# Moving one modulation vector behind the attention, spreading a projection among transposes, folding bias rows into VectorE's sums, and a four-buffer softmax

### What does this kernel compute?

```python
mod = silu(c) @ w_ada + b_ada             # 30 pieces of 512 columns, numbered 0..29
shift, scale, gate = split(mod)
h = rmsnorm(x) * (1 + scale) + shift
q, kv, gates, z = split(h @ w_in)         # "nsa" outputs 0..5; z is outputs 4 and 5
...
o = g_cmp * o_cmp + g_slc * o_slc + g_win * o_win
y = (o * silu(z)) @ w_out
x = x + gate * y
# attention: s = q k^T / sqrt(64) + mask; e = exp(s - max(s)); o = (e / sum(e)) v
```

### What does the change do?

- The load of modulation piece 5 moves from before the first compression weights (`cmp`) to the middle of the loads of the output projection. VectorE sums it after the attention, and TensorE closes it inside the output projection's second half. `ADA_ORDER`, `ready_count` and `summed_count` carry the new order of the pieces.
- The 48 products of the first z projection (`nsa` 4) ran in portions of 24, 8, 8 and 8 after the compressed scores. They now run in portions of 12 and 12 among the transposes of q, then 12, 4, 4 and 4 after the scores.
- The bias of each gate half is no longer added by TensorE through four products with the bias rows. A 2 KB row is loaded into partition 0 of a zeroed tile, and VectorE's first step adds it (multiply and add in place of multiply). The sum over partitions becomes one product of 512 columns in place of eight of 128.
- The attention's masked scores are scaled by -SCALE and reduced with a minimum, so that the reduction is itself the bias of the exponential. The separate VectorE step and its wait go away, ScalarE waits for each item's mask alone, and the masked tiles are four in place of two.

```diff
+ADA_ORDER = (0, 1, 2, 3, 4, 6, 7, 8, 9, 5, *range(10, 30))
+def ready_count(n):
+    return ADA_ORDER.index(n) + 1
+def acc_slot(n):
+    return 2 if n == 5 else n % SUMS
+def is_gate(n):
+    return n % 6 >= 4
...
-    s += [gemm("nsa", 0, w, 0, 512, both), ada(5), first_cmp]
+    s += [gemm("nsa", 0, w, 0, 512, both), first_cmp]
...
-    s += [gemm("nsa_out", j, o, 512 * j, 512, gated) for j in range(2)]
+    order = [(("nsa_out", 0), range(4)), (("nsa_out", 1), range(2)), (("ada", 5), range(4)), (("nsa_out", 1), range(2, 4))]
+    s.append(("beside_more", [key for key, part in order for _ in part],
+              [lots[key][i] for key, part in order for i in part], {("nsa_out", j): gated for j in range(2)}))
...
-            if kk == 0:
+            if kk == 0 and is_gate(n):
+                ins = dve.scalar_tensor_tensor(acc, w, s, gate_bias, ALU.mult, ALU.add)
+            elif kk == 0:
                 ins = dve.tensor_scalar(acc, w, s, None, ALU.mult)
...
-                for c in range(4):
-                    r = 4 * n + c
-                    mm = pe.matmul(bank[6][:, c * P:(c + 1) * P], ones, acc[:, c * P:(c + 1) * P],
-                                   start=True, stop=False)
-                    mm = pe.matmul(bank[6][:, c * P:(c + 1) * P], bias_pick(r), rows[0:120, 2, :],
-                                   start=False, stop=True)
+                mm = pe.matmul(bank[6][:, :], ones, acc, start=True, stop=True)
...
# into_norm (TensorE, output projection's second half)
-            for _ in range(6 * (kc_total - KC) + tile + TURN_BEHIND[0]):
+            for i in range(6 * (kc_total - KC) + tile + TURN_BEHIND[0]):
+                if layer == 0 and i == 8:
+                    ada_sum(pe, 5)
                 next(last)
...
# Attention
-                        dve.wait_ge(self.masked_done, 2 * p + 2)
-                        dve.tensor_scalar(self.bias[:, 2 * p:2 * p + 2, :], self.top[:, 2 * p:2 * p + 2, :], -SCALE, None,
-                                          ALU.mult).then_inc(self.bias_ready, 1)
...
-                mask, m, s = self.items[i][2], self.masked[:, i % 2, :], bank[i % 2]
+                mask, m, s = self.items[i][2], self.masked[i % 4], bank[i % 2]
                 dve.wait_ge(self.scored, i + 1)
-                if i >= 2:
-                    dve.wait_ge(self.exp_done, i - 1)
-                dve.tensor_tensor_reduce(m[:, 0:P], s[:, 0:P], mask[:, P:T], 1.0, NEG, ALU.add, ALU.max,
+                if i >= 4:
+                    dve.wait_ge(self.exp_done, i - 3)
+                dve.tensor_tensor_reduce(m[:, 0:P], s[:, 0:P], mask[:, P:T], -SCALE, -NEG, ALU.add, ALU.min,
                                          self.top[:, i, 0:1])
...
-                        act.wait_ge(self.bias_ready, p + 1)
...
+                act.wait_ge(self.masked_done, i + 1)
+                act.activation(pr[:, 0:P], m[:, 0:P], ACT.Exp, bias=self.top[:, i, 0:1], scale=-1.0,
                                accum_out=self.den[:, i, 0:1])
...
# nsa_dve, after the attention
             stream_ahead("dve", "nsa_out", 0)
-            ada_collect_up_to(10)
+            for kk in range(KC):
+                ada_beside(5, kk)
+            ada_collect_up_to(9)
...
# norm_dve
             stream_to("dve", last[-1])
+            if layer == 0:
+                ada_collect_up_to(10)
             residual_tile_dve(dve, layer, 0)
...
# nsa_pe
-            some(steps, 24)
-            pe.wait_ge(hidden_act, 1)
-            ada_sum(pe, 5)
             for _ in steps:
                 pass
             hidden_parts(1)
+            steps = gemm_steps(pe, "nsa", 4, from_lhs, "norm0", 512)
+            some(steps, 12)
...
             turn_tokens(pe, "qp", plain_rows, range(2, 4))
+            some(steps, 12)
...
             mm.then_inc(cmp_scored, 1)
-            steps = gemm_steps(pe, "nsa", 4, from_lhs, "norm0", 512)
-            some(steps, 24)
+            some(steps, 12)
             pe.wait_ge(cmp_exp, 1)
...
-            some(steps, 8)
+            some(steps, 4)
...
-                    some(steps, 8)
+                    some(steps, 4)
...
# SyncE, before the loads of unit u
+                if u in plan.gate_at:
+                    n = plan.gate_at[u]
+                    layer, c = ada_source(A, n)
+                    earlier = [v for v in plan.gate_at if v < u]
+                    if earlier:
+                        sp.wait_ge(ada_units, plan.units[earlier[-1]][2] + 1)
+                    else:
+                        sp.wait_ge(bias_cleared, 1)
+                    row = (A["ada_b"][0], A["ada_b"][1], A["b_ada_2"][0])[layer].rearrange("(o c) -> o c", o=1)
+                    sp.dma_start(gate_bias[0:1, :], row[:, c:c + 512]).then_inc(landed[u % RING], 16)
```

More of the change, by code:

```diff
@@ L116, with summed_count, ada_source @@
 ADA_ON_PE = (3,)
+ADA_ORDER = (0, 1, 2, 3, 4, 6, 7, 8, 9, 5, *range(10, 30))
[3 more added lines that the diff above has]
+    return 2 if n == 5 else n % SUMS
+def summed_count(n):
+    return sum(a not in ADA_ON_PE for a in ADA_ORDER[:ready_count(n)])
+def is_gate(n):
+    return n % 6 >= 4
+def ada_source(A, n):
+    layer = min(n // 6, 2)
+    return layer, 512 * (n - 6 * layer)
 class Plan:
@@ L129, in __init__ @@
         self.ada_at = {}
+        self.gate_at = {}
         self.slot_total = [0] * RING
@@ L139, in __init__ @@
                 elif kind in ("beside", "beside_more"):
-                    consumer = "ada" if key[i][0] == "ada" else "split"
+                    consumer = "split" if key[i][0] != "ada" else "pe" if key[i][1] in ADA_ON_PE else "ada"
                 slot = len(self.units) % RING
+                if consumer == "ada":
+                    n = key[i][1] if kind in ("beside", "beside_more") else key[i] if kind == "ada_mix" else key[1]
+                    if is_gate(n) and n not in self.gate_at.values():
+                        self.gate_at[len(self.units)] = n
+                        self.slot_total[slot] += 16
                 self.slot_total[slot] += 16 * len(dmas)
@@ L158, in __init__ @@
                     if name[0] == "ada":
-                        self.ada_at.update((u, name[1]) for u in mine)
+                        self.ada_at.update((u, name[1]) for u in mine if name[1] not in ADA_ON_PE)
                     else:
@@ L211, in column_units @@
     return lots
-ARENA = 21392
+ARENA = 21264
 UP_AT = 2048
@@ L262, in first_stages @@
     s.append(beside([(("nsa", 5), w, 2304)], range(8, 10), 2))
-    s += [gemm("nsa_out", j, o, 512 * j, 512, gated) for j in range(2)]
+    lots = {("nsa_out", j): column_units([(o, 512 * j, 512)], 512, KC) for j in range(2)}
+    lots["ada", 5] = ada(5)[2]
+    order = [(("nsa_out", 0), range(4)), (("nsa_out", 1), range(2)), (("ada", 5), range(4)), (("nsa_out", 1), range(2, 4))]
+    s.append(("beside_more", [key for key, part in order for _ in part],
+              [lots[key][i] for key, part in order for i in part], {("nsa_out", j): gated for j in range(2)}))
     lots = {n: iter(ada(n)[2]) for n in range(10, 14)}
@@ L385, in build @@
         one_column = sb("one_column", [P, 31])
-        rows = sb("rows", [P, 3, P])
+        rows = sb("rows", [P, 4, P])
+        gate_bias = rows.rearrange("p r c -> p (r c)")
         cols = sb("cols", [P, 3, P])
@@ L456, in build @@
         c_ready = sem("c_ready")
+        bias_cleared = sem("bias_cleared")
         ada_summed = sem("ada_summed")
@@ L459, in build @@
         dve_chain = sem("dve_chain")
-        act_chain = sem("act_chain")
         x_half, x_full = sem("x_half"), sem("x_full")
@@ L687, in ada_step @@
             u = plan.outputs["ada", n][1][kk // CHUNKS]
-            acc = ada_acc[:, n % SUMS, :]
-            if n >= SUMS and kk == 0 and n - SUMS not in ADA_ON_PE:
-                dve.wait_ge(ada_summed, n - SUMS + 1 - sum(a < n - SUMS for a in ADA_ON_PE))
+            acc = ada_acc[:, acc_slot(n), :]
+            if kk == 0:
+                earlier = [a for a in ADA_ORDER[:ready_count(n) - 1] if acc_slot(a) == acc_slot(n) and a not in ADA_ON_PE]
+                if earlier:
+                    dve.wait_ge(ada_summed, summed_count(earlier[-1]))
             k = kk % CHUNKS
@@ L708, in ada_step, with ada_beside @@
                 ins.then_inc(ada_units, 1)
-        def ada_beside(n0, i):
-            n, kk = n0 + i // 8, i % 8
+        def ada_beside(n, kk):
             ada_step(n, kk)
@@ L729, in ada_sum @@
             if n >= SUMS:
-                pe.wait_ge(mod_ready, TOGETHER[n][0] if n in TOGETHER else n)
-            acc = ada_acc[:, n % SUMS, :]
+                first = TOGETHER[n][0] if n in TOGETHER else n
+                pe.wait_ge(mod_ready, ready_count(4) if n == 5 else ready_count(first) - 1)
+            acc = ada_acc[:, acc_slot(n), :]
             sums = sum_columns(n)
@@ L759, in ada_direct @@
                 mm.then_inc(pe_units, 1)
-        def bias_pick(r):
-            return ident[0:120, r:r + 1].broadcast_to([120, P])
         collected = [0]
```

(72 more changed lines are left out.)

### What did one profiled run look like?

The page is one execution under the profiler, slowest core; times in us unless marked ns, Lnnn a source line. Parts: engine busy times, 40 slices in busy tenths (PEclk is TensorE's granted clock), DMA queues, the critical chain, the costliest instruction groups (busy, mean ns, idle before and its releaser), DMA issues. The chain is left out here.

```text
span 1237.7 us, 19929 instructions
## 1 busy us (share of the span) xinstructions
PE 1135.5 (92%) x7662; PEld 954.1 (77%) x7662; DVE 874.1 (71%) x1458; ACT 549.9 (44%) x989; POOL 152.3 (12%) x109
## 2 busy tenths in 40 slices
PE   6878899899898899999989999898988998999997
PEld 5657677777677688888878877787878876888886
DVE  5866798589786699965489946847576656855554
ACT  1333366433363634344477754433141435434542
POOL 0010131122331100000000002104033021000011
PEclk9988899999899999999999999998989999999999
DMA  8875343378654399976455552751102144955452
GB/s 321 288 269 196 112 136 121 109 227 293 219 190 137 106 325 328 342 241 187 153 173 178 169 186 90 249 189 36 37 1 72 59 152 153 318 186 185 160 199 69
DMA packets 143513, 221.63 MB, mean 179 GB/s; under 512 B 10855, under 2 KB 66747, under 8 KB 143291
## 3 DMA queue, kind: packets, MB, share of 16 engines
q1 hardware_dynamic: 140512, 216.37, 53.2%
q10 hardware_dynamic: 2907, 4.00, 0.9%
HBM read 219.28 MB, written 1.05 MB: 178 GB/s over the span
## 5 line engine op out<-in xcount | busy, mean ns | idle before, releaser
L533 DVE TENSOR_TENSOR w_parts<-ring,w_parts 128x1024 fp32r<-128x1024 f32 (+2 forms) x276 | 341.9, 1275 | 90.6 <-ACT w_parts L528 89.8
L528 ACT CAST w_parts<-ring 128x1024 fp32r<-128x1024 f32 (+2 forms) x288 | 290.0, 1036 | 259.6 <-PE bank L576 70.6
L574 PE MATMUL bank<-w_parts,lhs_hi 128*128 128x512 f32 (+2 forms) x960 | 385.2, 402 | 13.6 <-ACT w_parts L528 9.2
L576 PE MATMUL bank<-w_parts,lhs_lo 128*128 128x512 f32 (+2 forms) x960 | 377.2, 393 | 0.0
L589 PE MATMUL bank<-w_parts,lhs_hi 128*128 128x512 f32 (+2 forms) x960 | 266.6, 394 | 18.1 <-DVE w_parts L533 18.1
L589 PEld LDWEIGHTS bank<-w_parts,lhs_hi 128*128 128x128 f32 x960 | 180.4, 191 | 58.8 <-DVE w_parts L533 25.2
L574 PEld LDWEIGHTS bank<-w_parts,lhs_hi 128*128 128x128 f32 x960 | 184.3, 192 | 51.8 <-issue 13.2
L576 PEld LDWEIGHTS bank<-w_parts,lhs_lo 128*128 128x128 f32 x960 | 184.3, 192 | 32.3 <-issue 0.2
L704 DVE SCALAR_TENSOR_TENSOR ada_acc<-ring,c_act,ada_acc 128x512 f32<-128x512 f32 x203 | 168.7, 831 | 13.3 <-DMA ring<-in_ada_w 3.0
L574 PE MATMUL bank<-w_parts,up_hi 128*128 128x512 f32 x176 | 68.7, 390 | 0.0
L576 PE MATMUL bank<-w_parts,up_lo 128*128 128x512 f32 x176 | 68.5, 389 | 0.0
(11 more groups left out here) (359 smaller groups left out, 1455.6 us busy)
## 6 DMA issues: line engine op xcount, KB each, us to landing
ring<-in_w_ffn_up SPq DMA_DIRECT2D x176, 256.0 KB, 4.2
ring<-in_w_ada SPq DMA_DIRECT2D x72, 512.0 KB, 4.9
ring<-in_ada_w SPq DMA_DIRECT2D x48, 512.0 KB, 4.9
ring<-in_w_ffn_down SPq DMA_DIRECT2D x44, 512.0 KB, 4.6
ring<-in_w_in SPq DMA_DIRECT2D x44, 512.0 KB, 4.5
ring<-in_dil_w_in SPq DMA_DIRECT2D x32, 512.0 KB, 4.6
ring<-in_nsa_w_in SPq DMA_DIRECT2D x20, 512.0 KB, 4.6
ring<-in_w_in SPq DMA_DIRECT2D x20, 416.0 KB, 4.2
```

The source lines that it names most:

```text
L528: eng.copy(hi, raw).then_inc(hi_ready, 1)
L533: eng.tensor_tensor(lo, raw, hi.bitcast(F32), ALU.subtract).then_inc(lo_ready[who], 1)
L574: pe.matmul(b, x_hi, w, start=(k0 + k == 0), stop=False)
L576: mm = pe.matmul(b, x_lo, w, start=False, stop=False)
```

### What were the times without the change?

| | kernel before |
|---|---|
| median of three runs (lowest to highest) | 1241.46 us (1239.47 to 1242.06) |
| profiled execution, its own time | 1239.51 us |
| span of the profile | 1237.7 us |
| mean granted TensorE clock | 0.977 |
| TensorE busy | 1135.5 us, 92% of the span |
| VectorE busy | 874.1 us, 71% |
| ScalarE busy | 549.9 us, 44% |
| mean DMA traffic | 179 GB/s |
| mean VectorE modulation step (line 704, 203 of them) | 831 ns |
| gate sums on TensorE: product with ones (line 740), with bias (line 742) | 80 and 80 |
| the bias step of the softmax on VectorE (line 1199) | 24, median 172 ns |

### Did it help?

The kernel now needs 2.2% less time.

The changed kernel takes 1213.06 us (median of four runs, 1211.64 to 1215.57) against 1241.38 us before (now also four runs): 0.9776 times, with an interval of 0.9756 to 0.9797, or 28.3 us less. The profiled execution took 1211.64 us.

What follows compares the result with a forecast made beforehand. The prediction took TensorE, busy 92% of the span, to bound the kernel. Gate sums -8, piece 5 -5, z -3, attentions -4 and piece 5's later VectorE steps +2 sum to -18 us: 1223 us, range 1211 to 1233.

Steps and rivals of the forecast that it cites:

- four gains: Terms of the forecast: gate sums -8 us, piece 5 in front -5 us, z among the transposes -3 us, attentions -4 us.
- Attentions: Attention steps: exponentials can start some 0.8 us sooner, but only VectorE's 0.17 us for each of 24 steps counts: -4 us.
- Piece 5: Before the compression products: its 2 MB, 6.6 us at 317 GB/s, move to a stretch with idle bandwidth: -5 us.
- Gate sums: Ten gate halves on TensorE: one product of 512 columns has half the columns, 0.85 us less each: -8 us.
- First z projection among the transposes of q: 24 products fill the transposes' 2.5 us hole, against a wait of about 2 us at the compressed softmax: net -3 us.
- the products hold up the clock: Among the transposes of q, clock 0.90: the 24 z products keep TensorE's clock up, part of the net -3 us.
- Piece 5 behind the attention: Before the gated residual: VectorE's eight steps of 0.83 us fall mostly into its idle 5.74 us: +2 us.

### Why was the prediction right in its direction and too small?

The kernel was forecast to get 18 us faster, to 1223 us in a range of 1211 to 1233, and got 28.3 us faster (1241.38 to 1213.06 us), near the range's lower end. That it stayed inside is partly luck: of the four gains only that of the gate sums came out as reasoned, two were too small by far, and one did not come. The main cause of the outcome is the shorter chain from mask to exponential in the attentions: with VectorE's bias step and ScalarE's wait for it put back alone, the kernel took 1225.33 us, 12.3 us more. The second is the place of modulation piece 5: put back alone it cost 9.5 us (1222.56 us). The third is the gate sums, by an estimate from one of them 0.93 us for each of ten. These three add up to some 31 us against 28.3 us, so they do not add exactly.

**Attentions: forecast 4 us, measured 12.3 us. This is the step that failed most.** The prediction saw that ScalarE stood idle before each pair's exponentials and could start 0.8 us sooner, but reasoned that VectorE is nearly full there and counted only its 0.17 us a step. VectorE's busy share was no proof that it paced the attention. Two things were in it. First, the pace was set by a loop: scores on TensorE, masks on VectorE, exponentials on ScalarE, transposes on TensorE. What ScalarE starts later, TensorE gets later. TensorE's waits in the first attention show it: for exponentials and ScalarE's copies before (lines 1176 of matmul and weight load), and only short ones in front of the weight load after:

```profile
PEld bank L1176 <- ACT arena L1246: 8.5, 9, 1.7
PE bank L1176 <- ACT arena L664: 4.1, 6, 1.6
PE bank L1176 <- ACT arena L1246: 1.0, 1, 1.0
```
```profile
PEld bank L1213 <- ACT arena L1280: 3.0, 8, 0.7
```

In that stretch TensorE is busy 59.20 of 67.20 us before and 57.04 of 58.30 us after: now TensorE is hardly ever idle. Second, part of VectorE's busy time was blocked time. Three modulation steps of 0.74 or 0.48 us took 2.92, 2.67 and 2.92 us because GpSimd's split ran, 6.5 us in all; in the kernel after no such step of the first attention waits out a split that long (the worst takes 1.63 us). With the bias step alone put back, and ScalarE not waiting for it, these three came back and the first attention grew from 58.3 to 62.7 us; with ScalarE waiting as well it grew to 69.8 us. So of its 11.5 us, 4.3 us are the step and 7.1 us ScalarE's later start. These are single profiles, and with the old chain two kernels that are alike there differed by 3.2 us (67.23 and 70.39 us), so the shares are rough. That the stretch got shorter is clear: it took 57.44 to 58.35 us in all four kernels without the step.

**The four masked tiles brought nothing:** with two in their place the kernel took 1212.62 us. The prediction gave them no price, which was right.

**Piece 5: forecast a gain of 5 us in front and a cost of 2 us behind, measured 9.5 us net, and the mechanism was wrong.** The prediction priced 2 MB at the 317 GB/s of a stretch in which the DMA engines were 94% busy. Piece 5 in its old place, but with 16 of its 512 columns loaded, took 1241.64 us, against 1239.15 us for the kernel before beside it: without the bytes nothing was gained. What cost was the ring of six buffers through which all weights stream. Piece 5 held four of them until VectorE came to it, and the third load of compression weights was issued 6.6 us after the second (69.22 and 75.79 us). The busy DMA stretch was the consequence: the loads that had been held up then came all at once. TensorE waited for them, and the products that followed ran at the lower clock. That the buffers are the cause, and not VectorE's steps themselves, is read from the traces (VectorE was idle for 4.39 us right behind these steps); a larger ring was not tried.

**Gate sums: forecast 0.85 us each, measured 0.93 us** (13.70 less 12.77 us from the first gate sum to the first compression products). No run undid this part alone. From the second block's norm to the end, where six of the ten are, the kernel took 829.4 us before and 824.0 us after, 5.4 us less; six times 0.93 us are 5.6 us. But the same code there varied from 817.6 to 828.4 us in other profiles, so the match may be chance.

**First z projection among the transposes of q: forecast 3 us gained, measured none.** With the old order the total is 1213.47 us against 1213.06 us, and the stretch from the second compression products to the first attention is 1.25 us shorter in the old order. The transposes' hole did shrink, from 2.50 to 0.61 us. But the step "the products hold up the clock" failed: the clock falls in the compressed scores themselves in both kernels (to a mean of 0.57 from 116 to 118 us before, and of 0.58 from 107 to 109 us after), and ahead of them it was full in both. And the thinner portions uncovered VectorE's modulation steps, for which TensorE now waits 2.65 us. The prediction had counted 2 us for that wait.

**Piece 5 behind the attention: forecast a cost of 2 us, measured 0.5 us** (39.72 against 40.26 us through the output projection). VectorE's eight steps of 0.8 us fell nearly whole into its hole.

### What carries over to other kernels?

An engine's busy share says that it paces a stretch only if its instructions have their usual length there: look for records of one group that are several times as long as the rest, and at what ran beside them. In a loop over several engines, price a later start by what the last engine of the loop waits for, not by the time of the step taken out. In a ring, look at how long a load's buffer stays held, in the order of its reader's work, before pricing its bytes; a saturated DMA stretch may be only the burst behind a held-up queue, and a run with the same buffers and few bytes tells the two apart.

### What did the runs show of the hardware that was not expected?

VectorE and GpSimd shut each other out. A modulation step of 0.74 us whose record starts 0.01 to 0.02 us ahead of that of a GpSimd split of 2.36 us took 2.92 us. The Trainium skill, page "SBUF — State Buffer", section "SBUF: two separate sides", says that the two share a port pair as an exclusive lock for a whole instruction, for a VectorE instruction with two inputs from SBUF when GpSimd's reads SBUF too, and that the one that starts first has it. The trace agrees on the lock, 2.92 us being nearly 2.36 and 0.74 us together; who came first can't be read from starts so close. What had not been expected is that a step of four columns is enough to lose the turn: with it three such steps were long in each of four kernels, without it none in four.

TensorE's clock falls without a hole. In the kernel after, windows through the 32 compressed-score products of 30 columns (line 1754, from 105.55 us; the last two numbers ahead of GB/s are granted clock and DMA share):

```profile
105.50:107.00 1.50, 1.50 (x16) 1.50 (x14) 1.25 (x2) 1.48 (x3) 0.00 (x0) 1.00 0.05 11
107.00:109.00 2.00, 2.00 (x13) 2.00 (x12) 2.00 (x3) 1.27 (x1) 0.00 (x0) 0.58 0.17 18
109.00:110.60 1.60, 1.60 (x9) 1.60 (x9) 1.46 (x3) 0.00 (x0) 0.00 (x0) 0.50 0.79 287
```

By its records TensorE is busy throughout, and the clock goes from 2.4 to 1.2 GHz while it runs these narrow products; wide products that follow run at the low level until about 114 us. In the kernel before, where the scores start at 114.50 us, it is the same:

```profile
116.00:118.00 2.00, 2.00 (x13) 2.00 (x12) 2.00 (x3) 0.00 (x0) 0.00 (x0) 0.57 0.24 23
```

The time behind the first two mixers varies from one execution to the next: from the first row scale of the second block's norm to the end it took 824.0 us in the profile of the kernel after, 828.4 us with z's old order and 817.6 us with the bias step alone, though these three kernels are the same there. A change that is worth a few microseconds in one stage is better read from that stage than from one total.
